# A decoder block on eight cores: projection weights loaded earlier, keys copied by ScalarE, values made from unshifted tiles, and the final norm taken tile by tile

## The edit

- `w_v` is loaded as float32 right after the first 8 chunks of `w_ada` (the scale). VectorE multiplies it by the scale, so that values are projected from the transposed tile before scale and shift are applied to it. What the shift adds to every value row is one row (`VR`), made by 8 matmuls of `S1B` and `WVB` after the last tile. GpSimd adds it to each attention output, times 1 minus lambda.
- The 8 chunks of `w_ada` for the shift are loaded and reduced between x tiles 1 to 8; `HT` gets scale and shift after tiles 10, 12 and 14, and after the row. The queries and keys of head 0 follow the values of all tiles. `w_glu` is loaded after that row.
- ScalarE in place of VectorE copies keys and the transposed convolution input (`ut`).
- `w_qk` of heads 2 and 3 is loaded at slots 20 and 44, before at 36 and 72. `cg` 0 and 1 stand between the `xt` pieces, `cg` runs ahead of `co`, and pieces drawn into the gap for the layer norm cost 2 more of the slot's budget.
- In the second half of the feed-forward the last two column blocks go tile by tile, with two more weight buffers.

```diff
-    rest += [("xt", q, ct) for q in range(2) for ct in range(4)]
-    rest += [(k, i, 0) for i in range(32) for k in ("cg", "co")]
+    rest += [("xt", 0, 0), ("xt", 0, 1), ("cg", 0, 0), ("xt", 0, 2), ("xt", 0, 3), ("xt", 1, 0), ("cg", 1, 0),
+             ("xt", 1, 1), ("xt", 1, 2), ("xt", 1, 3)]
+    for i in range(32):
+        rest.append(("co", i, 0))
+        if i + 2 < 32:
+            rest.append(("cg", i + 2, 0))
...
                         item = qk[h + 1].pop(0)
+                        credit -= GAP_COST
...
+        OUT_ORDER = [[(nq, t) for nq in range(4) for t in range(8)],
+                     [(nq, t) for nq in range(2) for t in range(8)] + [(nq, t) for t in range(8) for nq in (2, 3)]]
...
+            e.dma_start(out=WVF, in_=tile(wv_d, 0, 8)).then_inc(d_wv, 16)
+            for t in range(NT):
                 x_load(t)
+                if 1 <= t < 9:
+                    ada_load(8 + t - 1)
...
-                if t == 7:
-                    e.dma_start(out=WGLU, in_=tile(wglu_d, 0, 8)).then_inc(d_wglu, 16)
...
+            g.wait_ge(p_vr, 1)
+            e.dma_start(out=WGLU, in_=tile(wglu_d, 0, 8)).then_inc(d_wglu, 16)
...
-                if s_ in (36, 72):
-                    h = s_ // 36 + 1
+                if s_ in (20, 44):
+                    h = 2 if s_ == 20 else 3
                     g.wait_ge(p_f, NUM[("k", h - 2, 3)] + 1)
                     qk_load(h)
...
                     g.inc(e.tensor_tensor(out=oe[:, 0, :, 0:128], in0=oe[:, 0, :, 0:128], in1=oe[:, 1, :, 0:128],
-                                          op=ALU.add), g_dd)
+                                          op=ALU.add))
+                    g.own()
+                    g.inc(e.tensor_tensor(out=oe[:, 0, :, 0:128], in0=oe[:, 0, :, 0:128],
+                                          in1=spread(VR[:, h, 0:1], (0, 2), (1, 128)), op=ALU.add), g_dd)
...
+            transposes1(0)
+            transposes1(1)
             for t in range(NT):
-                front(t, piece)
+                values1(t)
+                if t + 2 < NT:
+                    transposes1(t + 2)
...
+                if t == 15:
+                    pe.wait_ge(v_s1b, 1)
+                    pe.wait_ge(a_wvb, 1)
+                    pe.wait_ge(a_eb, 1)
+                    for kc in range(8):
+                        i = e.matmul(bank(7), lhsT=S1B[:, kc, :], rhs=WVB[:, kc, :], start=(kc == 0), stop=(kc == 7))
+                    pe.inc(i, p_vr)
+            for b in range(4):
+                pe.wait_ge(v_ht, b + 1)
+                for kind in ("q", "k"):
+                    piece(kind, 0, b, 0)
+                    piece(kind, 0, b, 1)
...
+                elif kind == "k":
+                    a_.wait_ge(p_f, NUM[key] + 1)
+                    a_.inc(e.copy(out=KT[a % 2][:, b * 512:(b + 1) * 512], in_=bk), a_k)
...
+            for kc in range(8):
+                ts(WV[:, kc, :], WVF[:, kc, :], A1[:, kc:kc + 1], None, ALU.mult, done=v_wv)
+            norm_tv(0)
+            for t in range(NT):
+                norm_xs(t)
+                if 1 <= t < 9:
+                    ada(8 + t - 1)
...
+                if t in (10, 12, 14):
+                    norm_affine((t - 10) // 2)
...
+                        if hf == 1 and nq == 2 and t >= 1:
+                            final_mean(n - 1)
+                        if hf == 1 and nq == 3 and t >= 1:
+                            final_scale(n - 1)
```

More of the change, by code:

```diff
@@ L176 @@
 LN_SLOTS = 11
+GAP_COST = 2
 QK_STEP = [4, 1, 4]
@@ L340, in build_nc @@
         XR = [V(o_AN + i * 4096, F32, 1024) for i in range(4)] + [V((11.25 + 4 * i) * KB, F32, 1024) for i in range(2)]
-        XR = XR + WAD + XR[0:2]
+        XR = [XR[t % 6] for t in range(NT)]
+        WVF = V(o_A, F32, 8, 512)
+        WVB = V(156.5 * KB, BF16, 8, 512)
+        S1B = V(o_A + 34 * KB, BF16, 8, 128)
+        VR = V(19.25 * KB, F32, 4, 128)
         CTH = V(o_A + 34 * KB, F32, 1024)
@@ L359, in build_nc @@
         gt2bc = V(o_AN, F32, 1024)
-        WO = [V(191 * KB, BF16, NF, 256), V(o_AN + 4 * KB + 512, BF16, NF, 256)]
+        WO = [V(191 * KB, BF16, NF, 256), V(o_AN + 4 * KB + 512, BF16, NF, 256),
+              V(o_HT + 16 * KB, BF16, NF, 256), V(o_U, BF16, NF, 256)]
         OUTS = [V(o_BW + 4 * KB, F32, 1024), V(o_A + 28 * KB, F32, 1024)]
+        WO_AT = [0, 1, 0, 1, 0, 1, 2, 3]
+        WO_USE = [1, 1, 2, 2, 3, 3, 1, 1]
+        OUT_ORDER = [[(nq, t) for nq in range(4) for t in range(8)],
+                     [(nq, t) for nq in range(2) for t in range(8)] + [(nq, t) for t in range(8) for nq in (2, 3)]]
         ACTT = V(o_T, BF16, NF, 1024)
@@ L382, in build_nc @@
         d_fw = [sem("d_fw%d" % i) for i in range(2)]
-        d_wo = [sem("d_wo%d" % i) for i in range(2)]
+        d_wo = [sem("d_wo%d" % i) for i in range(4)]
         d_out = [sem("d_out%d" % i) for i in range(2)]
         t_act, t_dve, t_pool = sem("t_act"), sem("t_dve"), sem("t_pool")
+        p_vr = sem("p_vr")
         p_tab, p_eb, p_tr1, p_v = sem("p_tab"), sem("p_eb"), sem("p_tr1"), sem("p_v")
@@ L397, in build_nc @@
         v_id, v_c, v_ada, v_adl, v_rb, v_t4, v_lamt = [sem("v_" + n) for n in ("id", "c", "ada", "adl", "rb", "t4", "lamt")]
-        v_tv1, v_xs1, v_ht = [sem("v_" + n) for n in ("tv1", "xs1", "ht")]
-        v_q, v_k, v_u, v_ut, v_cv, v_tvl, v_xn, v_u2, v_y, v_an = [sem("v_" + n) for n in (
-            "q", "k", "u", "ut", "cv", "tvl", "xn", "u2", "y", "an")]
+        v_tv1, v_xs1, v_ht, v_wv, v_s1b, v_vr = [sem("v_" + n) for n in ("tv1", "xs1", "ht", "wv", "s1b", "vr")]
+        v_q, v_u, v_cv, v_tvl, v_xn, v_u2, v_y, v_an = [sem("v_" + n) for n in (
+            "q", "u", "cv", "tvl", "xn", "u2", "y", "an")]
         v_bm, v_oe, v_rr, v_woa, v_ya, v_gb, v_gt, v_x1 = [sem("v_" + n) for n in (
@@ L477, in x_load, with ada_load @@
             def x_load(t):
[L478 to L481, removed]
+                if t >= 6:
+                    q.wait_ge(v_xs1, t - 5)
                 e.dma_start(out=XR[t], in_=x_d[t * 128:(t + 1) * 128, :]).then_inc(d_x[t], 16)
-            for j in range(16):
+            def ada_load(j):
                 if j >= 8:
@@ L489, in _ @@
                 e.dma_start(out=WAD[j % 8], in_=wadaT_d[m * 128:(m + 1) * 128, :]).then_inc(d_wad[j % 8], 16)
+            for j in range(8):
+                ada_load(j)
                 if j == 3:
@@ L494, in _ @@
                     e.dma_start(out=ch4, in_=bass.AP(rb_d.tensor, 124, [[1, 4], [1, 1]])).then_inc(d_tab, 16)
[L495 to L499, removed]
-                x_load(t)
[L501 to L504, removed]
+            e.dma_start(out=WVF, in_=tile(wv_d, 0, 8)).then_inc(d_wv, 16)
+            for t in range(NT):
+                x_load(t)
+                if 1 <= t < 9:
+                    ada_load(8 + t - 1)
+                if t == 3:
+                    q.wait_ge(v_t4, 1)
+                    e.dma_start(out=scr_d, in_=t4).then_inc(d_scr, 16)
+                if t == 5:
+                    q.wait_ge(d_scr, 16)
+                    e.dma_start(out=hank, in_=bass.AP(scr_d.tensor, 0, [[1, 128], [384, 4], [1, 256]])).then_inc(d_hank, 16)
             e.dma_start(out=CBB, in_=bass.AP(cb_d.tensor, 0, [[0, 128], [1, 512]])).then_inc(d_cbb, 16)
@@ L509, in _ @@
                 else:
-                    q.wait_ge(v_xs1, 4)
+                    q.wait_ge(v_xs1, NT)
                 m = 16 + j
@@ L540, in load_wo @@
         def load_wo(e, g, n):
-            if n >= 2:
+            if n >= 6:
+                g.wait_ge(p_fu, 88)
+            elif n >= 2:
                 g.wait_ge(p_fo, 8 * (n - 1))
-            e.dma_start(out=WO[n % 2], in_=tile(wfo_d, n % 4, NF)).then_inc(d_wo[n % 2], 16)
+            i = WO_AT[n]
+            e.dma_start(out=WO[i], in_=tile(wfo_d, n % 4, NF)).then_inc(d_wo[i], 16)
         @block.gpsimd
@@ L560, in _ @@
             g.inc(e.memset(neghalf, -0.5), g_set)
-            for i in range(2):
-                g.inc(e.memset(QZ[i], 0.0), g_z)
+            g.inc(e.memset(QZ[0], 0.0), g_z)
             g.inc(e.memset(VA[:, :, :, 128:130], 1.0), g_z)
-            g.wait_ge(v_ada, 6)
-            e.dma_start(out=WV, in_=tile(wv_d, 0, 8)).then_inc(d_wv, 16)
             g.wait_ge(g_set, 1)
@@ L700, in _ @@
             load_wo(e, g, 5)
[L701 to L707, removed]
+            load_wo(e, g, 6)
+            load_wo(e, g, 7)
+            for t in range(8):
+                g.wait_ge(v_tvf, 8 + t + 1)
+                half_power(rsC[:, 8 + t:9 + t], tvC[:, 8 + t:9 + t], 1, g_rsf)
         @block.tensor
@@ L725, in _, with values1 @@
             pe.inc(e.matmul(bank(6)[0:4, 0:383], lhsT=rbaug, rhs=oh_sb), p_tab)
[L727 to L732, removed]
+            def values1(t):
+                pe.wait_ge(a_cp1, t + 1)
+                pe.wait_ge(v_wv, 8)
                 if t >= 4:
@@ L738, in front @@
                 pe.inc(i, p_v)
[L739 to L742, removed]
             def scores(s_):
@@ L750, in scores @@
```

(113 more changed lines are left out.)

19 lines of the change are left out of this document (9 added, 10 removed).

## The computation

```python
ada = silu(c) @ w_ada + b_ada
sh1, sc1, gt1, sh2, sc2, gt2 = split(ada, 6)
h = rmsnorm(x, norm1_g) * (1.0 + sc1) + sh1
q, k, v, glu, gates = split(h @ w_in)                  # q, k, v: 512 columns each
lam = exp(sum(lq1 * lk1)) - exp(sum(lq2 * lk2)) + 0.2
w = softmax(q1 k1^T / 8 + bias) - lam * softmax(q2 k2^T / 8 + bias)   # 4 heads, causal
a = (rmsnorm(w @ v, attn_sub_g) * 0.8) @ w_o_attn
u = causal_depthwise_conv(u_lin * sigmoid(u_gate), conv_w, conv_b)    # 31 taps
cv = silu(layernorm(u)) @ w_o_conv + b_o_conv
x = x + gt1 * ((sigmoid(g_attn) * a + sigmoid(g_conv) * cv) @ w_out)
h2 = rmsnorm(x, norm2_g) * (1.0 + sc2) + sh2
fg, fu = split(h2 @ w_ffn_in)
x = x + gt2 * ((silu(fg) * fu) @ w_ffn_out)
return rmsnorm(x, final_g)
```

## Baseline

| | |
|---|---|
| median of 3 runs | 1169.65 us (1167.46 to 1171.53) |
| the profiled execution | 1165.73 us |
| its span on the slowest core (core 4) | 1164.0 us; all cores 1154.5 to 1164.0 |
| PE (TensorE matmul) busy | 1004.9 us, 86% |
| DVE (VectorE), ACT (ScalarE), POOL (GpSimd) busy | 613.2, 389.4 and 257.6 us |
| largest waits of PE | 21.8 us and 19.8 us for VectorE at the start, 13.9 us for the DMA of `w_qk`, 12.6 us for VectorE before the value products |

### Profiler output for the unedited kernel

The page is one execution under the profiler, slowest core; times in us unless marked ns, Lnnn a source line. Parts: engine busy times, 40 slices in busy tenths (PEclk is TensorE's granted clock), DMA queues, the critical chain, the costliest instruction groups (busy, mean ns, idle before and its releaser), DMA issues.

```text
span 1164.0 us, 18725 instructions; the slowest of 8 cores (1154.5 to 1164.0 us)
## 1 busy us (share of the span) xinstructions
PE 1004.9 (86%) x6440; PEld 586.8 (50%) x6538; DVE 613.2 (53%) x1139; ACT 389.4 (33%) x668; POOL 257.6 (22%) x337
## 2 busy tenths in 40 slices
PE   0189888789574899899999999999999999999993
PEld 0144555565433455454444444444598644445883
DVE  6534776754567436445678654343454345444335
ACT  0365554455236755553143221111110122221002
POOL 2211675675433125321011010000000000000001
PEclk9999998999887899999999999999999999999997
DMA  8992454600410001608100744447422054656223
GB/s 252 277 251 44 128 155 134 171 10 11 67 29 1 10 10 21 108 1 190 46 1 1 180 88 81 82 84 125 77 51 51 1 109 95 122 117 128 51 52 144
DMA packets 23959, 103.54 MB, mean 89 GB/s; under 512 B 2839, under 2 KB 3900, under 8 KB 19388
## 3 DMA queue, kind: packets, MB, share of 16 engines
q0 software_dynamic: 8688, 49.81, 24.7%
q1 hardware_dynamic: 15180, 52.54, 13.9%
HBM read 142.18 MB, written 8.39 MB: 129 GB/s over the span
## 4 chain that ended last, share of the span: by engine, by line
PE 72%; DMA 9%; DVE 6%; issue 5%; POOL 3%; ACT 2%; SPq 1%; DVEq 0%; POOLq 0%; ACTq 0%
PE ps L950 13%; PE ps L954 13%; PE ps L965 12%; PE ps L841 5%; PE ps L874 4%; PE ps L901 4%; DMA mem<-w_adaT 4%; PE ps L808 4%; PE ps L782 3%; PE ps L736 2%; PE ps L848 2%; PE ps L879 2%; DMA mem<-w_qk 2%; DMA scr<-mem 1%; PE ps L758 1%
## 5 line engine op out<-in xcount | busy, mean ns | idle before, releaser
L1140 DVE SCALAR_TENSOR_TENSOR mem<-mem,ps 128x512 f32<-128x512 f32 (+1 forms) x224 | 153.8, 687 | 208.9 <-ACT mem L1119 147.2
L950 PE MATMUL ps<-mem 128*128 128x512 bf16 x689 | 164.9, 379 | 3.6 <-DVE mem L1143 2.7
L954 PE MATMUL ps<-mem 128*128 128x512 bf16 x690 | 165.1, 379 | 0.7
L965 PE MATMUL ps<-mem 128*128 128x256 bf16 x1408 | 155.3, 273 | 2.1 <-DVE mem L1140 2.1
L1022 ACT ACTIVATE mem<-ps 128x1024 bf16<-128x1024 f32 x112 | 113.7, 1021 | 103.6 <-PE ps L758 103.3
L965 PEld LDWEIGHTS ps<-mem 128*128 128x128 bf16 x1408 | 137.3, 98 | 18.8 <-issue 3.0
L1119 ACT ACTIVATE mem<-ps 128x512 f32<-128x512 f32 x88 | 52.5, 597 | 276.3 <-PE ps L950 276.3
L551 POOL TENSOR_TENSOR mem<-mem 128x1 f32<-128x1 f32 (+2 forms) x81 | 60.8, 750 | 281.4 <-DVE mem L1137 273.6
L950 PEld LDWEIGHTS ps<-mem 128*128 128x128 bf16 x704 | 68.7, 98 | 86.2 <-issue 3.8
L954 PEld LDWEIGHTS ps<-mem 128*128 128x128 bf16 x704 | 68.9, 98 | 83.0
L1143 DVE TENSOR_TENSOR mem<-mem 128x512 bf16<-128x512 bf16 (+5 forms) x194 | 94.0, 498 | 20.3 <-ACT mem L1025 7.5
(11 more groups left out here) (103 smaller groups left out, 1195.7 us busy)
## 6 DMA issues: line engine op xcount, KB each, us to landing
mem<-w_adaT SPq DMA_DIRECT2D x48, 512.0 KB, 4.5
mem<-w_ffn_in POOLq DMA_DIRECT2D x22, 1024.0 KB, 8.8
mem<-x SPq DMA_DIRECT2D x32, 512.0 KB, 15.7
mem<-w_ffn_out POOLq DMA_DIRECT2D x8, 1408.0 KB, 12.8
out<-mem SPq DMA_DIRECT2D x16, 512.0 KB, 2.7
mem<-w_gate POOLq DMA_DIRECT2D x16, 256.0 KB, 9.7
mem<-w_qk POOLq DMA_DIRECT2D x4, 512.0 KB, 11.4
mem<-w_glu POOLq DMA_DIRECT2D x1, 2048.0 KB, 20.2
```

Source lines behind the costliest of these rows:

```text
L950: i = e.matmul(bank(b), lhsT=w[:, kc, fi * 128:(fi + 1) * 128], rhs=H2[:, kc, tcx * 512:(tcx + 1) * 512], start=(kc == 0), stop=(kc == 7))
L954: i = e.matmul(bank(b + 1), lhsT=w[:, kc, 256 + fi * 128:384 + fi * 128], rhs=H2[:, kc, tcx * 512:(tcx + 1) * 512], start=(kc == 0), stop= ...
L965: i = e.matmul(bank(fo % 6)[:, 0:256], lhsT=ACTT[:, f, t * 128:(t + 1) * 128], rhs=WO[(4 * hf + nq) % 2][:, f, :], start=(f == 0), stop=(f ...
L1140: return v.inc(e.scalar_tensor_tensor(out=out, in0=in0, scalar=sc, in1=in1, op0=op0, op1=op1), done)
```

## Timing with the edit

Change in run time: -1.1%.

| | before | after |
|---|---|---|
| median, us | 1169.65 (1167.46 to 1171.53) | 1156.03 (1155.79 to 1156.51) |
| ratio | | 0.9885, 95% interval 0.9863 to 0.9907 |
| spans of the cores in the profile, us | 1154.5 to 1164.0 | 1147.2 to 1154.5 |

The change made the kernel 1.2% faster, 13.6 us, where 33 were forecast. All medians here leave out runs in the chip's slower state; of the kernel before that is one run of four, 1301.9 us, with which its median would be 1170.59.

A forecast was written before the change was run, and what follows sets the result against it. The prediction saw gains in three places where TensorE is not what bounds: start 10, middle 16 and end 7 us, together 33 us, giving 1136.6 us. It predicted 1137 us, range 1128 to 1147.

The forecast's parts named there:

- the row that GpSimd now adds to each attention output: Attention outputs, middle of the kernel: GpSimd's added row was said to lie off the path, with no cost counted.
- The prediction's way to end slower: Attention steps: GpSimd and ScalarE, given more work, delay all 144 slots by 0.3 us (43 us), giving 1180 us; slower 0.02.
- The middle's gain: Middle of the kernel: 16 us, from the ended `w_qk` wait, `cg` between `xt` pieces and VectorE without the copies.
- TensorE's wait for `w_qk`: Head 3's weights, issued just before use: loaded 28 slots earlier they are there in time, and 13.9 us of wait goes.
- The new order: Layer norm's stage: `cg` between the `xt` pieces, together with VectorE without the copies, gives some 2 us.
- VectorE's relief: VectorE without the copies: counted together with `cg` between the `xt` pieces as some 2 us.
- The start: Until values, queries and keys are done: about 101 us in place of 114; gain taken as 10 us because of `w_glu`.
- the last tile's chain: Start, after the last x tile's load at 79 us: its remaining work was estimated to add 7 us.
- The forecast's own 108: Start: `w_glu`, asked for near 88 us and taking 20 us, makes the first GLU piece wait until 108 us.
- The end: After the last matmul: only the last tile's chain remains, 10.7 us in place of 17.6; gain 7 us.

## Afterwards

### Why the gain was 13.6 us and not 33

**Main cause: a small addition on GpSimd takes back 11 us.** The prediction held that the row that GpSimd now adds to each attention output lies off the path. That step failed. With the addition left out of the changed kernel it took 1144.8 us in place of 1156.0, and with one such addition put into the kernel before, that went from 1170.6 to 1179.9. It is 32 instructions of about 0.7 us, 23 us of an engine that is busy only 24% of the span; yet in the first two heads GpSimd also builds the bands, the weights of the convolution's products (13 products of 2.96 us), and it is the last link ahead of ScalarE's square of the attention output, which ScalarE awaits in its own order before the next exponential. That wait went from 22.7 to 34.9 us, and the first 68 of the 144 attention steps (slots), which are of these two heads, from 178.0 to 190.6, of which 10.0 came back without the addition. With the addition kept but put behind the signal to ScalarE, the kernel took 1151.9 us: about 4 us were its place in the chain, 7 its load on an engine that is late there (4.9 and 5.1 us if only these slots are counted). The prediction's way to end slower, in which GpSimd and ScalarE delay each of the 144 slots by 0.3 us, named the mechanism, but the cost was 0.19 us a slot and only in the first 68, where GpSimd has the bands to make.

**The middle's gain was right in its largest term.** TensorE's wait for `w_qk` was taken as on the path and worth 14 us. With the `w_qk` loads of heads 2 and 3 alone moved in the kernel before, the time fell from 1170.1 to 1156.2, by 13.9 us; nothing behind it gave it back.

**The new order was taken as a gain of some 2 us and costs 5.** The prediction (2 us for it together with VectorE's relief) looked at TensorE, idle between the transposed pieces of the layer norm, and filled it with gate projections. But ScalarE ends last there: 32 activations of 0.8 us, and with the pieces together it was busy 23.3 of 23.8 us. The gate tanh and the exponentials among them, with the waits that they bring, lengthen the stage from 22.7 to 29.4 us, and the output projections wait for its end. With the old order in the changed kernel the time was 1150.8 us, 5.2 less. The move of key and convolution copies to ScalarE wasn't told apart from none (1158.7 us with them on VectorE again, the intervals overlapping).

**The start: 10 us forecast, 4.5 measured** (6.3 on the slowest cores). The sum had the last values at 86 us: 79 for the loads and 7 for the last tile's chain. The last x tile landed at 74.9 us, earlier than that, but the values ended at 90.9, 16 us behind it. The mis-sized term is thus the 7 us: tiles that had landed before were still queued. From 73 to 87 us TensorE was busy 12.8, VectorE 12.1 and ScalarE 13.2 of 14 us. ScalarE has 2.4 us of work for each tile, and VectorE applies scale and shift to earlier tiles, three times some 2.7 us, before it scales the next one; the chain that ended last runs over VectorE. Which of them would give more wasn't tried. Queries and keys took 15.4 us and not 14, and ended at 107.8 where 101 was forecast (79, 7, 2 and 14 add up to 102). `w_glu` was forecast to land at 108 us and did so at 109.3, so the first GLU product began at 109.4, where it had been 115.3. The forecast's own 108 thus left 7 us and not the 10 that it took.

**The end: 7 us forecast, 8.2 measured.** From the last matmul to the end it is 9.4 us on every core, in place of 17.5 to 17.7; the sum had 10.7.

By these terms: 13.9 for `w_qk`, 6.3 at the start and 8.2 at the end are 28.4; less 11.2 for the addition and 5.2 for the order leaves 12.0. Measured were 13.6; the 1.6 us between aren't assigned to a part (the cores' own differences are as large). Of the 19.4 us between the forecast gain and the measured one, 11.2 are the addition, which the forecast put at nothing, 7 the order (5 lost and 2 forecast as won) and about 4 the start, while the end gave 1 more.

### What to carry to other kernels

An engine that is busy a quarter of the time can still end last where its work is bunched: price an added instruction by the waits of the stretch it goes into, not by the share of the span. Filling an idle engine pays only if no engine that is full must serve the filler, here ScalarE's tanh for each filled product. Before a large change, undo the largest single wait alone; here moving the `w_qk` loads was worth as much as all parts together.

### What the runs showed of the hardware

GpSimd's products and sums of 128x256 float32 took 0.64 us (median of 351 with no VectorE instruction beside 40% or more of their time, eight cores of the changed kernel) but 1.52 us (median of 152) when that much of it lay beside VectorE's 128x1024 `scalar_tensor_tensor` of two operands in memory, the reduction of `w_ada`; in the kernel before it was 0.62 and 1.59 us. Beside every other kind of VectorE instruction the medians of the changed kernel were 0.75 us or less. The delay falls on VectorE too: each of the 102 reductions of the changed kernel (of 256 on the eight cores) that began while GpSimd was in a product or sum of 128x256 or 128x1536 ended 1.08 us after it, so that single ones took up to 3.68 us, where their median is 1.23. So here the one that begins later gets going only when the other is done. This is part of why GpSimd is late in heads 0 and 1, where each core has 32 such reductions, and an instruction added on GpSimd can also hold up VectorE there. The Trainium skill, SBUF — State Buffer, section "Who interferes with whom", says that a VectorE instruction with two inputs in SBUF contends with a GpSimd instruction that reads SBUF; the traces agree, by the 0.64 and 1.52 us. How much of the 11 us it accounts for was not tried.
